# Twenty-four outstanding weight conversions in place of five, and other assumed times in the static order

## The edit

The conversions' pool gets 24 semaphores, so that on the chip a conversion waits for the one 24 before it. In the scheduler's own clock a conversion still waits for an earlier one, the sixth before it (`PACE`), and is taken to last 5.2 us per MB (2.7 us for a chunk), whatever else is under way, where it was 3.6 us per MB times the number of channels in use. Any other scheduled DMA is taken to land 3 us later than before, though its channel is free as before. What each instruction computes is unchanged; the order on the engines follows from the new times.

```diff
     LAT = 0.08
     SLACK = 0.8
+    PACE = {"cv": 6}
...
-        past, n = self.landed.get(pool, []), len(self.S.pools[pool][0])
+        past, n = self.landed.get(pool, []), self.PACE.get(pool, len(self.S.pools[pool][0]))
         if len(past) >= n:
             st = max(st, past[-n] + self.LAT)
...
             at = max(self.t[q] + 2.0, self.t[ch])
-            land = at + mb * 3.6 * self._share(ch, at)
-            self.t[ch] = land
+            land = at + (mb * 5.2 if pool == "cv" else mb * 3.6 * self._share(ch, at) + 3.0)
+            self.t[ch] = land - (0.0 if pool == "cv" else 3.0)
...
-        for name, n in (("ring", R), ("x", 8), ("cv", 5), ("wb", 4), ("par", 6), ("st", 8), ("sto", 2)):
+        for name, n in (("ring", R), ("x", 8), ("cv", 24), ("wb", 4), ("par", 6), ("st", 8), ("sto", 2)):
```

## The program it belongs to

```python
def hybrid_layer(x, ...):
    hn = rms_norm(x, norm1_g)
    g_b, g_c, x_a, x_l, g_l = split(hn @ w_in)              # 1024 -> 5 * 512
    out_a = g_b * causal_conv3(g_c * x_a)
    h_seq = rg_lru(causal_conv4(x_l) + lru_conv_b, h0, ...)  # two 8-head gates, then a scan over time
    out_b = h_seq * gelu(g_l)
    x = x + concatenate([out_a, out_b]) @ w_out
    hm = rms_norm(x, norm2_g)
    return x + square(relu(hm @ w_up)) @ w_down              # 1024 -> 4096 -> 1024
# y = rms_norm(hybrid_layer(x), norm_f_g), and the last states of the convolutions and the scan
```

## Where the time went without the edit

| | before |
|---|---|
| median of 3 runs (range) | 1026.97 us (1026.3 to 1028.44) |
| the profiled execution, its span | 1027.16 us, 1025.6 us on the slowest core |
| PE, DVE, ACT, POOL busy in the span | 81%, 51%, 43%, 30% |
| chain that ended last: PE, DMA | 60%, 27% |
| of the chain, `wscr<-wall` | 13% |

### Profiler output for the unedited kernel

The page is one execution under the profiler, slowest core; times in us unless marked ns, Lnnn a source line. Parts: engine busy times, 40 slices in busy tenths (PEclk is TensorE's granted clock), DMA queues, the critical chain, the costliest instruction groups (busy, mean ns, idle before and its releaser), DMA issues.

```text
span 1025.6 us, 14964 instructions; the slowest of 8 cores (1007.3 to 1025.6 us)
## 1 busy us (share of the span) xinstructions
PE 831.1 (81%) x4124; PEld 402.9 (39%) x4200; DVE 519.1 (51%) x695; ACT 441.4 (43%) x816; POOL 303.8 (30%) x454
## 2 busy tenths in 40 slices
PE   1624445654669899999999999899999989999893
PEld 1211222221234444444444444344444455544751
DVE  3767857867366855004666441474851447410401
ACT  3656755676147823004387111449420348200411
POOL 2333544556302641002236100226500225200310
PEclk9766666877789999999999999999999999999897
DMA  9998899999715452558654335845255677555991
GB/s 222 242 254 198 138 142 127 126 127 129 95 43 146 133 153 62 154 152 242 182 145 143 103 106 154 282 140 148 56 157 152 187 222 202 142 153 151 276 315 72
DMA packets 74418, 163.41 MB, mean 159 GB/s; under 512 B 9440, under 2 KB 9568, under 8 KB 73312
## 3 DMA queue, kind: packets, MB, share of 16 engines
q1 hardware_dynamic: 60768, 110.19, 38.2%
q0 software_dynamic: 8240, 33.82, 21.7%
q10 hardware_dynamic: 5328, 18.43, 5.8%
HBM read 172.05 MB, written 31.52 MB: 198 GB/s over the span
## 4 chain that ended last, share of the span: by engine, by line
PE 60%; DMA 27%; issue 4%; DVE 4%; ACT 2%; POOL 1%; POOLq 0%; ACTq 0%; DVEq 0%; SPq 0%
PE ps L876 23%; PE ps L868 18%; DMA wscr<-wall 13%; PE ps L637 11%; PE ps L828 6%; DMA sb_uT<-wall 6%; DMA sb_xsl<-xp 2%; DMA sb_wout<-wout 2%; DMA yp<-sb_xsl 1%; DMA sb_ring<-wscr 1%; PE ps L601 1%; DVE sb_t_xc L731 1%; POOL sb_t_rig L474 1%; DVE sb_t_xc L482 1%; DVE sb_hb L478 1%
## 5 line engine op out<-in xcount | busy, mean ns | idle before, releaser
L868 PE MATMUL ps<-sb_hT,sb_ring 128*128 128x512 bf16 (+1 forms) x1257 | 264.1, 366 | 7.5 <-DMA sb_ring<-wscr 3.5
L876 PE MATMUL ps<-sb_ring,sb_uT 128*128 128x512 bf16 x1127 | 251.2, 379 | 1.3
L474 POOL TENSOR_TENSOR sb_uT<-sb_rl 128x512 bf16<-128x512 bf16 (+1 forms) x80 | 83.4, 1043 | 454.2 <-ACT sb_stat L471 281.4
L471 ACT ACTIVATE sb_hb<-sb_xsl 128x1024 bf16<-128x1024 f32 x70 | 73.6, 1052 | 334.0 <-DVE sb_xsl L474 218.8
L868 PEld LDWEIGHTS ps<-sb_hT,sb_ring 128*128 128x128 bf16 x1280 | 127.0, 100 | 131.1 <-issue 14.9
L876 PEld LDWEIGHTS ps<-sb_ring,sb_uT 128*128 128x128 bf16 x1152 | 112.2, 98 | 133.4
L474 DVE TENSOR_TENSOR sb_xsl<-ps,sb_xsl 128x512 f32<-128x512 f32 (+1 forms) x57 | 44.9, 826 | 224.0 <-PE ps L876 184.5
L637 PE MATMUL ps<-sb_hT,sb_ring 128*128 128x512 bf16 (+1 forms) x628 | 128.9, 352 | 1.2 <-DVE sb_mix L474 0.6
L471 ACT ACTIVATE sb_rl<-ps 128x512 bf16<-128x512 f32 (+1 forms) x160 | 87.1, 552 | 94.9 <-PE ps L868 62.0
L601 PE MATMUL ps<-sb_identb,sb_hb 128*128 128x128 bf16 x416 | 38.0, 252 | 67.1 <-DVE sb_hb L478 67.0
L474 DVE TENSOR_TENSOR sb_uT<-sb_rl 128x512 bf16<-128x512 bf16 (+1 forms) x80 | 46.6, 584 | 88.9 <-ACT sb_rl L471 70.4
(11 more groups left out here) (71 smaller groups left out, 722.9 us busy)
## 6 DMA issues: line engine op xcount, KB each, us to landing
sb_ring<-wscr SPq DMA_DIRECT2D x400, 256.0 KB, 2.9
wscr<-wall POOLq DMA_DIRECT2D x64, 256.0 KB, 12.2
sb_xsl<-xl ACTq DMA_DIRECT2D x16, 512.0 KB, 26.0
sb_xsl<-xp ACTq DMA_DIRECT2D x16, 512.0 KB, 8.7
yp<-sb_xsl POOLq DMA_DIRECT2D x16, 512.0 KB, 9.2
sb_uT<-wall POOLq DMA_DIRECT2D x16, 256.0 KB, 20.2
wscr<-sb_uT SPq DMA_DIRECT2D x16, 256.0 KB, 10.8
sb_wout<-wout POOLq DMA_DIRECT2D x4, 512.0 KB, 7.2
```

The lines of the kernel that those rows point to most:

```text
L471: return OP("act", dur, lambda e: e.activation(out=out, in_=in_, func=func, **kw), rd_, wr_)
L474: return OP(eng, dur, lambda e: e.tensor_tensor(out=out, in0=in0, in1=in1, op=op), rd_, wr_)
L868: lambda e, kc=kc: e.matmul(out=bank_ap(b, N), lhsT=slot[:, kc * 128:(kc + 1) * 128], rhs=h2[:, kc * 512:kc * 512 + N], start=(kc == 0), s ...
L876: lambda e, i=i, j=j: e.matmul(out=bank_ap(bs[j]), lhsT=uT[:, (2 * kp + i) * 512 + j * 128:(2 * kp + i) * 512 + (j + 1) * 128], rhs=slot[: ...
```

## Forecast, written ahead of the run

GpSimd's queue was taken to hold the early stretch, TensorE to limit the late half. Of 73.4 us of removed waits (47.0 and 26.4), a third was to come back: 1027 - 24 = 1003 us, range 982 to 1028 us.

## On the chip

Change in run time: -2.8%.

The changed kernel takes 998.14 us (median of 4 runs) against 1026.63 us (median of 4 runs) beside it: a ratio of 0.9716, 95% interval 0.9684 to 0.9747. The profiled execution took 998.38 us, with a span of 996.8 us on its slowest core.

A forecast was written before the change was run, and what follows sets the result against it.

The forecast's parts named there:

- GpSimd's queue holds the early stretch, not a compute engine: Early, before M0's output projection at 266.21 us: no compute engine is full; GpSimd's queue, waiting for conversions, holds the stretch.
- the conversions land no sooner: At 200 to 250 us DMA engines are 0.99 busy, so conversions land no sooner; M0's up projection needs only their first half.
- a third of 73.4 us of waits comes back, 24 us: Of 73.4 us of GpSimd's waits on conversions that the change removes, a third, 24 us, was estimated to be gained.
- The bound beside it: VectorE, 72% busy at 200 to 250 us, leaves at most 28% of the first 266 us, or 74 us, to gain.
- The 47.0 us on conversions to the scratch: First term of the 73.4 us: GpSimd's waits on conversions to the scratch, 47.0 us, which the change takes away.
- The 26.4 us on conversions to SBUF: Second term of the 73.4 us: GpSimd's waits on conversions to SBUF, 26.4 us, which the change takes away.
- the work behind that point is unchanged and simply starts earlier: Behind the start of M0's output projection: TensorE's work is unchanged and starts earlier, giving 1027 - 24 = 1003 us.
- The way to the other side: Up to 24 conversions delay row and ring-slot loads, the new order adds TensorE waits: 1036 us; chance of slower 0.15.

## Afterwards

### Why the prediction was right, and where its sum was not

The main cause: before the change, GpSimd's in-order queue stood still for 44.0 us, in 29 waits, for conversions of weights to land, between 109 and 266 us, and products of the recurrent branch stood behind those waits; conversions made up 86.9% of the chain that ended last in that stretch. With only the wait moved from the fifth to the 24th conversion before, and every engine's order as it was, the kernel took 1004.5 us against 1026.6 us. With only the scheduler's pace for conversions changed (2.7 us a chunk), and five semaphores as before, it took 999.9 us; there GpSimd waited for no conversion between the first one to the scratch and M0's output projection (M0 is the first tile of the core's own rows). Both remove the same wait, so they don't add: with both it took 997.5 us, and with the 3 us for other DMAs as well, which is the change, 997.9 us.

The step "GpSimd's queue holds the early stretch, not a compute engine": right. The output projection of M0 moved from 266.2 to 246.1 us with the same work ahead of it (VectorE 113.11 and 115.15 us busy). The Trainium skill, in "DMA: Bandwidth & Descriptors", section "Anatomy of one DMA — SWDGE (gpsimd) path", says that DMA engines don't wait on semaphores, and that the wait is the issuing sequencer's, before dispatch. The trace agrees: the 44.0 us stand in GpSimd's own row, ahead of its DMA issues, and copies and products that need no DMA come behind them.

The step "the conversions land no sooner": right, and the gain did not need it. With 24 semaphores in the old order the last conversion to the scratch was issued at 244.1 us in place of 270.1 us and landed near 279 us as before; the median from issue to landing was 26.4 us in place of 12.2 us, and the kernel was still 22 us faster. In the changed kernel the last one was even issued later, at 287.9 us.

The step "a third of 73.4 us of waits comes back, 24 us": the total was near (28.5 us), but its parts were not those of the sum, and that it came near is in part luck, since the third was worked out from no row. (The bound beside it, that VectorE leaves 28% of the first 266 us, took the share of one stretch of 50 us for all; VectorE was busy for 183.25 of 266.2 us, 69%.) The 73.4 us had two terms. The 47.0 us on conversions to the scratch gave 20.5 us, under half. The 26.4 us on conversions to SBUF, and 12.6 us more on conversions to ring slots that the sum left out, gave nothing: the first conversion to the scratch went out at 109 us in both traces. There the change only traded one wait for another. The four loads of the output projection's weights are booked as writes of one buffer, so that the second waits on GpSimd's queue for the first, and the first sits in the DMA queue behind the conversions: issued at 73.4 us before and at 52.2 us after the change, it landed at 93 to 94 us either way, and that wait grew from 9.5 to 21.8 us. With the four booked as four buffers, in the order of the change, the kernel took 979.1 us, 18.8 us less than the changed kernel. The prediction listed what the change removes without asking which wait in the same queue ends last once it is gone. The Trainium skill's "DMA: Bandwidth & Descriptors", section "Two DMAs through the same engine are not ordered", asks for such a wait ahead of a dependent DMA; these four write different columns and depend on nothing of each other, and the run shows what the needless wait cost.

The step "the work behind that point is unchanged and simply starts earlier": wrong by 8.7 us. The part from M0's output projection to the end took 750.7 us in place of 759.4 us. That is the order and not the semaphores: with the semaphores alone it was 759.0 us, with the new order and five semaphores 744.2 us. Within the order it is the 3 us for other DMAs: in the changed kernel without them that part took 763.2 us. The work there is the same (3648 weight loads of TensorE in each run), but TensorE waits less: ahead of its transposes of normalized rows 11.1 us after the change, where it was 16.6 us before and 20.7 us in the changed kernel without the 3 us. But it is no gain of its own, since without the 3 us the stretch before that point was 10.2 us shorter, and the time was 997.5 us.

The way to the other side, that up to 24 conversions make the loads of rows and ring slots late: it did not come. Among the conversions, between 109 and 200 us, two loads of rows landed a median of 22.4 us after their issue before and 22.3 us after the change, and loads of ring slots 46.3 us (nine) and 39.2 us (ten). And the new order took waits out of TensorE's full half, as said above.

What stays open: with the old pace the kernel stays at 1004 to 1006 us though 24 semaphores leave it no wait for a conversion to the scratch, with the new pace it is at 997 to 1000 us. On the same chip that is 1004.5 and 997.5 us, or 1006.1 and 999.9 us: 6 to 7 us belong to the order, but no run took them apart further. Nor is it shown why the 3 us make the projection start as much later as they save behind it, or what four buffers alone would give the kernel before.

### What to carry to other kernels

A DMA issue that waits on an engine's in-order queue stops all that stands behind it there (here for 44.0 us); the wait goes away with more semaphores, or with an issue order whose assumed pace is near the measured one, and the second needs no more semaphores. Before the waits of one kind are counted as gain, look in the same queue for the wait that ends last without them: here a wait on a buffer that four independent loads shared held the queue until the same moment, and taking it away as well gave 18.8 us. A milestone says little across two different orders, even with the same work on either side of it: here the order that started M0's output projection at 234.6 us ended at 997.8 us, one that started it at 246.1 us at 996.8 us. Compare the times to the end.

### What had not been expected of the hardware

A backlog of conversions in the DMA queue harmed little that could be seen: with the semaphores alone the conversions' median from issue to landing more than doubled (12.2 to 26.4 us), while that of the other loads issued among them, between 109 and 200 us, moved far less. Before, and with the semaphores alone (count, size, median us to landing):

```profile
sb_ring<-wscr SPq DMA_DIRECT2D x9, 256.0 KB, 46.3
sb_xsl<-xp ACTq DMA_DIRECT2D x2, 512.0 KB, 22.4
...
sb_ring<-wscr SPq DMA_DIRECT2D x10, 256.0 KB, 50.5
sb_xsl<-xp ACTq DMA_DIRECT2D x2, 512.0 KB, 22.6
```

The ring slots (`sb_ring`) come 4 us later, the rows (`sb_xsl`) 0.2 us. The medians of the whole execution say nothing of this: over all 400 loads a ring slot took 2.9 us before, since most are issued when the conversions are over.

And a DMA share of 0.94 to 1.00 over the first 93 to 109 us did not mean that nothing was to be gained there: with one wait less, the same work of VectorE (68.46 us by 109.4 us in the changed kernel, 69.65 us by 92.7 us with four buffers, in the same order) was done 17 us earlier.

```profile
0.00:109.40 109.40, 39.77 (x197) 19.45 (x198) 68.46 (x93) 61.35 (x117) 38.39 (x75) 0.75 0.94 224
```

This is the changed kernel, up to its first conversion to the scratch, and this the run with four buffers, up to its own:

```profile
0.00:92.70 92.70, 38.81 (x196) 19.21 (x197) 69.65 (x93) 61.27 (x117) 38.70 (x75) 0.82 1.00 238
```
